# Decoder trunk on 8 cores: later shift-adds in layer 1's norms, and a new order for tile 2's output weights and norm

### What does this kernel compute?

```python
def rmsnorm(x, g):
    xf = x * lax.rsqrt(jnp.mean(x * x, axis=-1, keepdims=True) + EPS)
    return xf * g
def modulate(h, shift, scale):
    return h * (1 + scale[:, None, :]) + shift[:, None, :]
def gmlp_module(h, w_in, b_in, ln_g, ln_b, w_s, b_s, w_out, b_out):
    a = jax.nn.gelu(h @ w_in + b_in)
    u, v = a[..., :GMLP_WIDTH], a[..., GMLP_WIDTH:]
    v = layernorm(v, ln_g, ln_b)
    mixed = chunk_mix(v, w_s, b_s)
    return (u * mixed) @ w_out + b_out, v
def swiglu(h, w_gate, w_up, w_down):
    return (jax.nn.silu(h @ w_gate) * (h @ w_up)) @ w_down
...
    for i in range(DEPTH):     # layer 0: convolution mixer, layer 1: gMLP mixer
        ...
        h = modulate(rmsnorm(x, norm_mix_g[i]), sh1, sc1)
        ...                    # out = mixer of h
        x = x + g1[:, None, :] * out
        h = modulate(rmsnorm(x, norm_ffn_g[i]), sh2, sc2)
        x = x + g2[:, None, :] * swiglu(h, ffn_w_gate[i], ffn_w_up[i], ffn_w_down[i])
    return rmsnorm(x, final_norm_g), ...
```

### What was edited?

Four orders change; no instruction is added or taken away. In norms with one buffer (`lag == 0`, layer 1's) the add of chunk c is emitted ahead of the product of chunk c + 1, one background step later than before. The four pieces of output weights of tile 2 are loaded ahead of the first FFN unit's three pieces, which stood after the second. In tile 3's `o_tile` the background takes one step for each output chunk in place of two, so the norm of tile 2 (`('h', 2)`) goes on under the first FFN unit. At the end, the last sub-tile takes one more background step after its second hidden chunk, and the root of the first half (`lrs`) is emitted ahead of the last down product (`ldn`).

```diff
@@ weight_plan
         wo = [('wo', t, h) for h in range(4)]
-        p += (wo[:2] + unit(1, 0) + wo[2:]) if t == 2 else wo
+        p += wo + unit(1, 0) if t == 2 else wo
@@ norm
         for c in range(KC):
+            if lag == 0 and c:
+                emit(('nfin', nid, c - 1))
             emit(('nst', nid, c))
-            if c >= lag:
+            if c >= lag > 0:
                 emit(('nfin', nid, c - lag))
             yield
-        for c in range(KC - lag, KC):
+        for c in range(KC - max(lag, 1), KC):
             emit(('nfin', nid, c))
@@ ffn_tile
             emit(('gu', l, u, sub, hc, bank(), bank(), hid, place))
             tick()
+            if (l, u, sub, hc) == (1, NU - 1, NSUB - 1, 1):
+                bg.step(1)
@@ ffn_tile, the last sub-tile
                 emit(('lsum', 0, bank()))
+                emit(('lrs', 0))
                 emit(('ldn', 1, 4, [bank() for _ in range(4)], hid))
-                emit(('lrs', 0))
                 emit(('lout', 0))
@@ o_tile
-            bg.step(2)
+            bg.step(2 if t < NTI - 1 else 1)
```

### What did one profiled run look like?

One profiled execution on the slowest core, in us unless ns is written; L12 is line 12 of the kernel. 1 busy time (PEld: TensorE's weight loads), 2 busy tenths in 40 slices (PEclk: granted clock), 3 DMA queues, 4 the chain that ended last, 5 costly groups with the idle time before them and its releaser, 6 DMA issues.

```text
span 1840.1 us, 27773 instructions; the slowest of 8 cores (1818.7 to 1840.1 us)
## 1 busy us (share of the span) xinstructions
PE 1663.3 (90%) x10184; PEld 895.6 (49%) x10184; DVE 931.4 (51%) x1781; ACT 590.5 (32%) x864; POOL 69.8 (4%) x118
## 2 busy tenths in 40 slices
PE   1999989868999999999988899978879999999995
PEld 1345545533465555564444444434454646555643
DVE  1464574753444456344556465654443444463455
ACT  2544455745311101115322434335541111111143
POOL 1200000000000000000000000000000000000000
PEclk7877789989999999999999999999989999999998
DMA  9982469062243235250434731353410401142013
GB/s 191 234 180 56 88 173 209 1 224 57 37 85 64 53 70 105 45 92 1 115 72 104 172 115 58 127 98 132 115 24 1 70 1 35 22 79 40 1 69 117
DMA packets 41897, 162.38 MB, mean 88 GB/s; under 512 B 3328, under 2 KB 15360, under 8 KB 27778
## 3 DMA queue, kind: packets, MB, share of 16 engines
q0 software_dynamic: 17568, 112.87, 30.3%
q1 hardware_dynamic: 24196, 47.73, 7.8%
HBM read 214.07 MB, written 27.72 MB: 131 GB/s over the span
## 4 chain that ended last, share of the span: by engine, by line
PE 75%; DMA 7%; DVE 6%; ACT 6%; issue 4%; DVEq 0%; ACTq 0%; POOL 0%; SPq 0%; POOLq 0%
PE PS L840 75%; DMA Wada<-w_ada 2%; DMA Wgo<-w_out 1%; DVE X L1345 1%; DMA Wpw<-w_pw 1%; DMA Wgo<-scr_wo 1%; DVE X L1337 1%; DVE TMh L1345 1%; ACT L1099 1%; DMA Wg<-w_gate 1%; DVE TMf L1345 1%; ACT Hf L1126 1%; DMA gv<-VFs 1%; DMA scr_b<-BBR 0%; ACT BBR L1211 0%
## 5 line engine op out<-in xcount | busy, mean ns | idle before, releaser
L840 PE MATMUL PS<-HID,Wd 128*128 128x512 bf16 (+2 forms) x1792 | 322.8, 337 | 20.7 <-DVE HID L1337 18.0
L1345 DVE SCALAR_TENSOR_TENSOR X<-PS,MOD,X 128x512 f32<-128x512 f32 (+3 forms) x488 | 282.9, 631 | 100.5 <-PE PS L840 99.7
L1257 ACT ACTIVATE SGT<-PS 128x512 f32<-128x512 f32 (+1 forms) x220 | 112.5, 514 | 683.8 <-PE PS L840 656.4
L1337 DVE TENSOR_TENSOR HID<-SGT,PS 128x512 bf16<-128x512 f32 (+1 forms) x220 | 127.7, 583 | 396.4 <-PE PS L840 357.8
L840 PEld LDWEIGHTS PS<-HID,Wd 128*128 128x128 bf16 x1792 | 175.1, 99 | 159.7 <-issue 28.3
L840 PE MATMUL PS<-Hf,Wg 128*128 128x512 bf16 (+1 forms) x880 | 176.1, 344 | 25.6 <-ACT Hf L1150 25.3
L840 PE MATMUL PS<-Hf,Wu 128*128 128x512 bf16 (+1 forms) x880 | 173.3, 340 | 0.0
L840 PE MATMUL PS<-Hh,Wu 128*128 128x512 bf16 (+1 forms) x880 | 171.5, 338 | 0.0
L840 PE MATMUL PS<-Hh,Wg 128*128 128x512 bf16 (+1 forms) x880 | 171.5, 338 | 0.0
L840 PE MATMUL PS<-Hc,Wpw 128*128 128x512 bf16 x512 | 135.8, 431 | 16.8 <-ACT Hc L1150 10.4
L840 PE MATMUL PS<-UM,Wgo 128*128 128x512 bf16 x512 | 117.6, 390 | 20.9 <-DMA Wgo<-scr_wo 9.0
(11 more groups left out here) (201 smaller groups left out, 1520.0 us busy)
## 6 DMA issues: line engine op xcount, KB each, us to landing
Wada<-w_ada POOLq DMA_DIRECT2D x24, 1024.0 KB, 10.8
Wgu<-scr_wu POOLq DMA_DIRECT2D x12, 1024.0 KB, 5.6
Wgo<-scr_wo POOLq DMA_DIRECT2D x12, 1024.0 KB, 5.5
Wg<-w_gate POOLq DMA_DIRECT2D x10, 1024.0 KB, 11.7
Wu<-w_up POOLq DMA_DIRECT2D x10, 1024.0 KB, 16.1
Wd<-w_down POOLq DMA_DIRECT2D x10, 1024.0 KB, 14.5
X<-xp SPq DMA_DIRECT2D x8, 1024.0 KB, 14.8
Wpw<-w_pw POOLq DMA_DIRECT2D x6, 1024.0 KB, 18.1
```

Source lines behind the costliest of these rows:

```text
L840: ins = pe.engine.matmul(out, lhsT=a, rhs=m, start=(start and i == 0), stop=(stop and i == n - 1))
L1257: a.activation(out=SGT[place][hc % 2][:, 0:n], in_=PS[:, b1, 0:n], func=AF.Silu).then_inc(*ACT.did('sg', l, u, sub, hc))
L1337: return v.tensor_tensor(out=out, in0=in0, in1=in1, op=op)
L1345: return v.scalar_tensor_tensor(out=out, in0=in0, scalar=s, in1=in1, op0=op0, op1=op1)
```

### How fast was the old version?

| | |
|---|---|
| Time, median of 3 runs | 1868.69 us (1845.17 to 2081.98) |
| Profiled execution | 1841.61 us, span of its slowest core 1840.1 us |
| Spans of the 8 cores | 1818.7 to 1840.1 us |
| Granted TensorE clock, slowest core (0) / fastest core (5) | 0.948 / 0.973 |
| TensorE busy | 1663.3 us (90%) |
| VectorE busy | 931.4 us (51%) |
| ScalarE busy | 590.5 us (32%) |
| DMA | 162.38 MB, mean 88 GB/s |
| Chain that ended last | TensorE 75%, DMA 7%, VectorE 6%, ScalarE 6%, issue 4% |

### What did the forecast say?

TensorE, busy 90% of the span, was taken as the bound; pauses priced at 9, 6, 9, 3 and 1 sum to 28 us off 1841.6, about 1814, put at 1824 us for slower other runs; 8 in 10 between 1800 and 1855.

### Faster or slower?

Faster: a run takes 1.3% less time than it did.

| | before | after |
|---|---|---|
| Median of 5 runs | 1865.11 us (1840.21 to 2081.98) | 1826.48 us (1806.97 to 1829.09) |
| Ratio after / before | | 0.987, 95% interval [0.9826, 0.9914] |
| Profiled execution, span of its slowest core | 1840.1 us (core 0) | 1824.9 us (core 6) |
| Spans of the 8 cores | 1818.7 to 1840.1 us | 1791.6 to 1824.9 us |
| Median granted clock of the dies | 0.958, 0.966 | 0.963, 0.952 |

The change makes the kernel 1.3% faster, and the interval (0.9% to 1.7%) lies clear of no change. Ratios leave out executions in which one die ran at a clearly lower granted clock, which the medians of five still hold.

A forecast was written before the change was run, and what follows sets the result against it.

The forecast's parts named there:

- Later add: Layer 1's norms: one step of lag lets VectorE's other work fill ScalarE's wait, closing TensorE pauses in tile 3; 6 us.
- One step per output product in tile 3: First FFN unit: stretching tile 2's norm under it moves that norm's end and tile 3's squares away; 9 of about 13 us.
- Order of the output weights: Tile 2's output product: loading all four weight pieces first removes the 9.04 us pause and slow matmuls after it; 9 us.
- Tile 3's gate weights: Tile 3's first gate weights, wanted 9 us earlier, come late; part of the slower case of about 1852 us.
- The end: End of the kernel: root moved up, 3 us, and extra final-norm step, 1 us.
- earlier root: End of the kernel: with the first half's root moved up, the first scaling fills VectorE's 3.52 us wait; 3 us.
- extra step: End of the kernel: one extra final-norm step gains 1 us.
- Lower clock for want of gaps: Gapless TensorE is granted a lower clock, as core 0 at 0.948; part of the slower case of about 1852 us.

### Why was the prediction right, and which of its terms was not?

The forecast was 1824 us, within 2%, from a sum of 28 us; measured were 1826.48 us and a ratio of 0.987 [0.9826, 0.9914]. From tile 3's value product to the end the cores became 34.1 us faster (median of eight, 653.4 to 619.3). That the sum came out near is luck in part: one term was far too small and another far too large.

**The main cause is the later shift-add: made alone in the kernel before, it takes 24.7 of the 34.1 us,** some 3 of them by a shorter wait for weights that is scatter between executions. It removes one wait from ScalarE's queue. With the add right behind its product, ScalarE stood waiting for VectorE ahead of all 32 adds of the layer's FFN norms; with one step between, it waits 27 times and about half as long. From the views of the norm's product tile, before and then after (idle ScalarE time until that product: us, times):

```profile
its engine sat idle before it (us, times) until:
  DVE TMh L1345: 43.0, 32
```
```profile
its engine sat idle before it (us, times) until:
  DVE TMh L1349: 23.6, 27
```

**Later add: booked 6, undoing it costs 16.9, alone it gives 24.7.** The mechanism was as forecast: one step of lag lets VectorE's other work fill ScalarE's wait. The size was off, because the forecast counted only the pauses that the trace named after the GELU and the last output product (2.69 and 3.31 us and small ones). TensorE's pauses of 7.59 and 3.55 us in the first FFN unit carried VectorE's name, but VectorE was waiting for a SiLU. ScalarE came to the first SiLU only 9.7 us after the unit's first matmul, because each output product of tile 3 had cost it 4.61 us where TensorE took about 3.5; in the second sub-tile three of the four SiLUs stood behind an add that had waited 1.36 us for its product. In the changed kernel with the background's two steps put back, so that only the add differs there, an output product takes ScalarE 3.46 us, the first SiLU comes after 4.6 us, 5.0 sooner, and one pause of 2.56 us is left, 5.0 shorter than 7.59.

**One step per output product in tile 3: booked 9, undoing it costs 1.0, alone it gives 4.0.** The forecast blamed the late norm of tile 2 and tile 3's squares among the SiLUs, and booked the gain to fewer background steps. This is the term that failed: "stretching tile 2's norm under the unit moves both out of that place". Alone it does shorten the first unit's two cut sub-tiles, from 39.1 to 30.0 us, but the norm of tile 3 is pushed on under the next sub-tiles, and the rest of the FFN grows by 5.6 us (468.2 to 473.8; 472.1 on the two cores whose clock stayed up at the end). Next to the later add it has nothing left to do: 27.7 us with two steps, 27.6 with one, although with two the squares still stand among the SiLUs. The forecast booked a gain for a remedy whose cause another part of the change had already removed.

**Order of the output weights: booked 9, undoing it costs 7.6.** The mechanism was right: no core of the changed kernel waits for these weights, and with the old order put back all eight do, 1.72 to 8.13 us. The 9 was the pause of before's slowest core, where the eight cores had 2.10 to 9.04. The new order was not run alone. The slow matmuls behind the pause went with it (15.84 to 13.98 us for the same work). Tile 3's gate weights, which the forecast feared late, were in time on seven cores after the change, and 0.60 us late on the eighth (core 5).

**The end: booked 4, undoing it costs 3.8 in the last stretch.** Right: VectorE's wait for the first half's root fell from 3.52 to 0.42 us. How the 3.8 divide between the earlier root (booked 3) and the extra step (booked 1) is not shown.

**Lower clock for want of gaps: not seen where gaps were closed.** The forecast feared that a TensorE without pauses is granted a lower clock, and pointed to core 0 with its mean of 0.948. What sets that core apart stands early in the kernel: from 177 to 222 us cores 0 and 1 were granted 0.81 before, the other six 0.94 to 1.00; that is in layer 0, which the change does not touch. In the first FFN unit the granted clock rose from 0.82 to 1.00. Before, TensorE stood idle for 7.59 us, and the 16 matmuls of 264 columns behind the pause took 3.68 us, where 16 like them took 1.96 us soon after:

```profile
1353.80 1.96 PE L840 MATMUL PS<-HID,Wd 128*128 128x264 bf16 x16
```

So a pause cost more than its length: from 1343 to 1352.9 us the granted clock was 0.50, the lower of the engine's two levels (1.2 and 2.4 GHz), and TensorE took up its work there. The Trainium skill ("TensorE: Matmul & The Clock Gate", "What's actually happening") says the same of an idle array; this trace agrees, with 0.50 and 3.68 against 1.96 us.

**Why the slowest cores show 15 us where the stretches show 34.** In the profiled execution of after, cores 6 and 7 reached tile 3's value product at 1206.35 and 1200.79 us, the other six at 1173 to 1192, and core 0, the slowest of before, at 1183.72. Core 6 lost 22.6 us against core 0 there, and gained 37.8 from there on (656.4 to 618.6 us). The loss is mostly clock and lies ahead of the stretch that the forecast priced: from 980 to 1090 us core 6 was granted 0.81, where core 0 of before had 0.98; by estimate that alone is 19 us (110 x (1 - 0.81 / 0.98)). That the change itself brings it is not shown: in the profiled executions of the other seven kernels (before, and the six with one part undone or one part alone) no core is below 0.97 in the same window. So the nearness of 1826.48 to 1824 us is luck too: 34 us came off where 28 were booked, and the 22.6 us that the slowest core lost ahead of that stand in no term of the forecast.

### What carries over to other kernels?

In a queue that runs in program order, put a short dependent operation one turn behind the one that feeds it, so that the wait is filled by the other engine's work; then look at the turn time of the helper engine against the main engine's, for a helper that is a little slower per turn builds up a delay that appears later, under another engine's name. Before booking a gain for a pause, follow the pause back past the engine named, and book it to one part of the change alone. With several parts in one change, undo each and also make the main ones alone: undoing shows what is no longer needed, only a part alone shows what it can do.

### What did the runs show of the hardware?

Cores of one die need not share a granted clock. From 980 to 1090 us after the change (length; TensorE busy; granted clock; DMA share; GB/s), core 4 and then core 6 of the same die:

```profile
980.00:1090.00 110.00, 102.38 (x682) 0.98 0.52 138
```
```profile
980.00:1090.00 110.00, 107.36 (x667) 0.81 0.51 125
```

Core 6 is busier (107.36 us) with fewer recorded matmuls, at 0.81, between its two levels: eight of its 512-column matmuls take 2.27 us from 967 us on, and 1.89 us again from 1121 us. The 0.81 came to cores by pairs: 6 and 7 here; from 177 to 222 us cores 2, 3, 6 and 7 of the same execution, with 0.95 to 1.00 on the other four, and cores 0 and 1 of the execution before the change. The Trainium skill ("TensorE: Matmul & The Clock Gate", "Seeing it yourself") tells of a peak-current limit at 13/16 of the clock that takes a whole die; 0.81 agrees with the ratio, and core 4's 0.98 does not agree with the whole die.

A table switch on ScalarE cost its load and no more: in the kernel before, the load ahead of the FFN's first SiLU starts at 1341.10 us, 0.02 us after the add before it ended, and takes 1.28 us, and the SiLU starts at 1342.39. The Trainium skill ("ScalarE activation tables: per-element evaluation and per-set limits", "What a function is on this engine") gives 1283 ns, and the trace agrees.
